# Chunked RWKV-7 recurrence in a hybrid layer: another way to the inverse of a 64x64 triangular system

**Trace summary.** How to read it: one execution, slowest core, us unless ns; L and a number is a source line. 1 busy time by engine, 2 the same in 40 slices (tenths; PEclk the granted TensorE clock), 3 DMA queues, 4 the chain that set the end, 5 groups by cost and what they waited for, 6 DMA issues and landing times. The chain is left out here.

```text
span 757.7 us, 20961 instructions; the slowest of 8 cores (747.5 to 757.7 us)
## 1 busy us (share of the span) xinstructions
PE 640.8 (85%) x9305; PEld 528.1 (70%) x9312; DVE 445.6 (59%) x667; ACT 318.0 (42%) x497; POOL 149.1 (20%) x115
## 2 busy tenths in 40 slices
PE   4999999997897969998877677686777748899997
PEld 3788788887864837775477677586667736678885
DVE  4751459372486344754975544545554359799995
ACT  5702201111276444432654334244333336487873
POOL 0212122241002010301654244233341000000000
PEclk9999999999999989999999999989988978999999
DMA  8411011024295600000010011012001019989991
GB/s 247 154 56 55 29 55 56 29 105 149 99 283 159 197 0 1 1 1 1 2 32 4 4 32 59 4 31 59 5 25 46 23 37 310 359 250 342 331 334 50
DMA packets 22553, 76.15 MB, mean 100 GB/s; under 512 B 2624, under 2 KB 3520, under 8 KB 22080
## 3 DMA queue, kind: packets, MB, share of 16 engines
q1 hardware_dynamic: 22320, 74.78, 30.6%
q10 hardware_dynamic: 144, 0.04, 0.0%
HBM read 73.24 MB, written 0.52 MB: 97 GB/s over the span
## 5 line engine op out<-in xcount | busy, mean ns | idle before, releaser
L334 PE MATMUL psum<-u,split 128*128 128x512 f32 (+1 forms) x248 | 93.2, 376 | 14.4 <-DVE u L389 11.0
L565 DVE TENSOR_TENSOR last_split<-kept,last_split 128x1024 fp32r<-128x1024 f32 x80 | 93.3, 1218 | 4.3 <-ACT last_split L560 4.3
L335 PE MATMUL psum<-u,split 128*128 128x512 f32 (+1 forms) x248 | 92.1, 371 | 0.0
L336 PE MATMUL psum<-u,split 128*128 128x512 f32 (+1 forms) x248 | 92.0, 371 | 0.0
L560 ACT ACTIVATE last_split<-kept 128x1024 fp32r<-128x1024 f32 x80 | 78.4, 1051 | 0.0
L265 POOL TENSOR_TENSOR split<-raw,split 128x1024 fp32r<-128x1024 f32 x16 | 40.4, 2526 | 132.7 <-ACT split L280 132.7
L280 ACT ACTIVATE split<-raw 128x1024 fp32r<-128x1024 f32 x16 | 17.0, 1060 | 117.8 <-PE psum L336 111.0
L334 PEld LDWEIGHTS psum<-u,split 128*128 128x128 f32 x248 | 47.2, 190 | 24.5 <-DVE u L389 11.5
L573 PE MATMUL psum<-last_split,own_split 128*128 128x512 f32 x144 | 58.3, 405 | 5.1 <-DVE own_split L2044 2.2
L1249 ACT ACTIVATE work<-psum 128x512 f32<-128x512 f32 (+1 forms) x60 | 36.6, 653 | 57.9 <-PE psum L1612 25.5
L1382 DVE TENSOR_TENSOR work<-work,psum 128x256 f32<-128x256 f32 (+1 forms) x64 | 30.5, 484 | 46.4 <-PE psum L1607 25.7
(11 more groups left out here) (300 smaller groups left out, 1387.5 us busy)
## 6 DMA issues: line engine op xcount, KB each, us to landing
kept<-w_last SPq DMA_DIRECT2D x80, 512.0 KB, 9.0
raw<-w_first SPq DMA_DIRECT2D x16, 512.0 KB, 3.2
raw<-w_own SPq DMA_DIRECT2D x12, 512.0 KB, 6.6
tiles_rk<-x SPq DMA_DIRECT2D x8, 512.0 KB, 11.5
attn_tiles<-w_own SPq DMA_DIRECT2D x6, 512.0 KB, 7.0
kept<-w SPq DMA_DIRECT2D x2, 1024.0 KB, 6.9
attn_tiles<-w_tok SPq DMA_DIRECT2D x1, 1120.0 KB, 8.9
tiles_rk<-w_own SPq DMA_DIRECT2D x2, 512.0 KB, 6.2
```

The source lines that it names most:

```text
L334: pe.matmul(out, W[:, s, 0, c, :], hi_of(U)[:, c, cols], start=c == 0, stop=False)
L335: pe.matmul(out, W[:, s, 0, c, :], lo_of(U)[:, c, cols], start=False, stop=False)
L336: last = pe.matmul(out, W[:, s, 1, c, :], hi_of(U)[:, c, cols], start=False, stop=c == KC - 1)
L565: dve.tensor_tensor(self.W[s][:, 1], self.raw[self.raw_slot(u)[0]], self.W[s][:, 0].bitcast(F32), ALU.subtract).then_inc(self.split[s], 1)
```

**Timings so far.**

| stretch of core 6, us | PE busy | DVE busy | ACT busy | POOL busy | granted clock | DMA share |
|---|---|---|---|---|---|---|
| 347 to 374, low-rank products and the first preparation | 22.34 | 19.19 | 12.66 | 13.52 | 0.87 | 0.01 |
| 441 to 469, an iteration of the recurrence | 20.51 | 14.86 | 9.73 | 8.51 | 0.88 | 0.18 |
| 469 to 497, the next one | 20.33 | 14.32 | 9.78 | 9.95 | 0.94 | 0.02 |
| 497 to 525, the next one | 21.53 | 14.31 | 9.45 | 10.00 | 0.88 | 0.11 |
| 609 to 622, the last steps of the state | 6.37 | 5.92 | 1.89 | 0 | 0.73 | 0.01 |
| 622 to 660, outputs | 30.89 | 33.21 | 23.29 | 0 | 0.87 | 0.98 |
| 660 to 700, outputs | 38.86 | 36.75 | 31.90 | 0 | 1.00 | 0.92 |

**Reference program.**

```python
w = -jax.nn.softplus(-(w0 + jnp.tanh(wl) @ w_lora_up)) - 0.5
decay = jnp.exp(-jnp.exp(w.astype(f32)))
a = jax.nn.sigmoid(a0 + al @ a_lora_up)
...
def step(state, inp):
    r_t, w_t, k_t, v_t, kk_t, a_t = inp
    sa = jnp.einsum('bhvk,bhk->bhv', state, -kk_t)
    state = (state * w_t[:, :, None, :] + sa[..., None] * (kk_t * a_t)[:, :, None, :]
             + v_t[..., None] * k_t[:, :, None, :])
    return state, jnp.einsum('bhvk,bhk->bhv', state, r_t)
```

**Patch.**

- The inverse of `it` is built by block doublings: from the strict lower triangle's 2x2 blocks (`w1`) five times `W += W^T-side product` with masks `l_4` ... `l_64`. A doubling is 16 products and 4 transposes of 128x128 (`merge_in`), a masked copy of the products by VectorE (`crossing`) beside a copy of the transposes by ScalarE (`turned`), 16 products (`merge_out`) and one add of 128x512 by VectorE (`merge`).
- The powers and their copies, the two mergers, the masks on GpSimd and the product `p_g` of 64x128 go; `outer_inverse`, `outer_keys` and an addition `keys_out` come, `addition` has half its products.
- Transposes of keys, values and the rest are 4 transposes of 128x128 instead of 16 products with a 64x64 identity.
- All products of a head pair use the four corners (rows and columns 0 to 63 and 64 to 127) of the array in turn; only `outer_inverse` and `outer_keys` use two.
- The low-rank products of decay and rate contract over their 64 rows each, rows 0 to 63 and rows 64 to 127.
- `LAST_AHEAD` is 14 instead of 10, and the kept region has 16 slots instead of 14.

```diff
-LAST_AHEAD = 10
+LAST_AHEAD = 14
...
+            def crossing(it, n):
+                wait(f"p_x{n}", it)
+                dve.tensor_tensor(by_side(X), sides(1), mask(f"l_{n}"), ALU.mult).then_inc(sem(f"x{n}"), 1)
+            def merge(it, n):
+                W = by_side(Ws[it % 2])
+                wait(f"p_z{n}", it)
+                add(W, W, sides(1), f"z{n}")
...
+            def turned(it, n):
+                wait(f"p_t{n}", it)
+                copy(T_, whole(0), f"t{n}")
...
-            def product(out, lhs, rhs, done):
-                for m in range(4):
+            def straight(out, lhs, rhs, done):
+                for i in range(8):
                     for c in range(2):
                         r = rows(c)
-                        last = pe.matmul(out[r, m], lhs[r, m], rhs[r, m], start=True, stop=True)
+                        last_ = pe.matmul(out[r, i], lhs[r, i], rhs[r, i], start=True, stop=True)
             def crossed(out, lhs, rhs, done):
                 for m in range(4):
-                    for h in range(2):
-                        for c in range(2):
-                            r, i = rows(c), 4 * h + m
-                            last = pe.matmul(out[h][side(h, c), m], lhs[r, i], rhs[r, i], start=True, stop=True)
+                    for a, b in CORNERS:
+                        last_ = pe.matmul(out[rows(b), a, m], lhs[rows(a), 2 * m + b], rhs[rows(a), 2 * m + b],
+                                          start=True, stop=True)
+            def turn(b, src, done):
+                for m in range(4):
+                    last_ = pe.transpose(PS[:, b, P * m:P * m + P], flat(src[:, 2 * m:2 * m + 2, :]), cst(A, "ident"))
...
-                    pe.matmul(PS[:, decay_bank, :], LORA[:, 0, j * P:(j + 1) * P], LOW[:, cols], start=True,
+                    pe.matmul(PS[:, decay_bank, :], LORA[rows(0), 0, j * P:(j + 1) * P], LOW[rows(0), cols], start=True,
                               stop=True).then_inc(sem("p_decay"), 1)
-                    pe.matmul(PS[:, rate_bank, :], LORA[:, 1, j * P:(j + 1) * P], LOW[:, cols], start=True,
+                    pe.matmul(PS[:, rate_bank, :], LORA[rows(1), 1, j * P:(j + 1) * P], LOW[rows(1), cols], start=True,
                               stop=True).then_inc(sem("p_rate"), 1)
...
+            def merge_in(it, n):
+                W, N = Ws[it % 2], Ns[it % 2]
+                wait(BEFORE[n], it)
+                if n == 4:
+                    wait("nr", it)
+                    wait("h", it - 1)
...
+                crossed(sides(1), N, W, f"p_x{n}")
+                turn(0, W, f"p_t{n}")
+            def merge_out(it, n):
+                wait(f"x{n}", it)
+                wait(f"t{n}", it)
+                crossed(sides(1), T_, X, f"p_z{n}")
+            def outer_keys(it):
...
+                straight(whole(6), M, H, "p_mh")
...
+            def outer_inverse(it):
+                W, Bt = Ws[it % 2], Bts[it % 2]
+                wait("b_out", it)
+                wait("z64", it)
+                straight(whole(0), W, Bt, "p_h")
```

More of the change, by code:

```diff
@@ L1150, in bc2, with flat, by_side, whole @@
         return ap.unsqueeze(1).to_broadcast([P, 2, C])
[L1152 to L1170, removed]
+    def flat(x):
+        return x.rearrange("p a b -> p (a b)")
     def eight(x, it):
         return x[:, it, :].rearrange("p (a b) -> p a b", b=C)
[L1175 to L1181, removed]
+    def by_side(x):
+        return x.rearrange("p (m s) n -> p s m n", s=2)
     IDENT8 = bc8(cst(A, "ident64"))
[L1185 to L1190, removed]
+    def whole(b):
+        return PS[:, b, :].rearrange("p (a n) -> p a n", n=C)
+    def sides(b):
+        return PS[:, b:b + 2, 0:4 * C].rearrange("p s (m n) -> p s m n", n=C)
+    NEW_LM = PS[:, 4:6, :].rearrange("p s (m x n) -> p s m x n", x=2, n=C)
+    corner = lambda k: PS[:, 6:8, C * k:C * k + C]
+    HR_OUT, MHR_OUT = (PS[:, 7, 2 * C * n:2 * C * n + 2 * C].rearrange("p (h n) -> p h n", n=C) for n in range(2))
+    BONUS = PS[:, 6, 2 * C:2 * C + OWN]
+    S_OUT, Y_OUT = (PS[:, 3, C * n:C * n + C] for n in range(2))
+    MERGES = (4, 8, 16, 32, 64)
+    BEFORE = {4: "w1", 8: "z4", 16: "z8", 32: "z16", 64: "z32"}
     def scan_steps(it):
@@ L1239, in _ @@
                         wait(n, 2 * j + 1)
+                elif kind == "turned":
+                    if u == 0:
+                        for n in ("p_decay", "p_rate"):
+                            wait(n, ITS - 1)
                 else:
@@ L1292, in _ @@
                     wait("p_q", pv)
-                    wait("pp", pv)
-                    copy(halves(eight(A8, pv)), pair(1), "qq")
+                    copy(by_side(eight(A8, pv)), sides(4), "qq")
                 if now:
-                    powers(it, "l4", "n4", L4, N4)
-                    powers(it, "l8", None, L8, None)
+                    turned(it, 16)
                 if more:
[L1299 to L1302, removed]
+                    wait("p_n", nx)
+                    copy(by_side(Ns[nx % 2]), sides(6), "nr")
                 if it == NORM_AT:
@@ L1323, in _ @@
                 if now:
[L1324 to L1332, removed]
+                    wait("p_h", it)
+                    copy(H, whole(0), "h")
+                    if own(it):
+                        own_wait("p_hr", it)
+                        copy(HR, HR_OUT, "hr")
         @block.gpsimd
@@ L1365, in _ @@
                 for f in range(2):
[L1366 to L1372, removed]
+                    last_ = pool.tensor_tensor(DGs[nx % 2][f], part(bc8(cst(A, "ident64")), f), part(W_LAST, f), ALU.mult)
+                last_.then_inc(sem("dg"), 1)
         @block.vector
@@ new lines, in scan, with keys_out, transition @@
+                last_.then_inc(sem("state"), 1)
+            def keys_out(it):
+                wait("k_out", it)
+                wait("p_mh", it)
+                add(Kts[it % 2], Kts[it % 2], whole(6), "km_out")
+            def transition(it):
+                wait("dg", it)
+                wait("p_p", it)
+                for f in range(2):
+                    last_ = dve.tensor_tensor(by_side(part(eight(D8, it), f)), by_side(DGs[it % 2][f]),
+                                              sides(4)[:, :, 2 * f:2 * f + 2], ALU.add)
+                last_.then_inc(sem("pp"), 1)
@@ L1629, in addition @@
-            def addition(it):
-                Bt, Kt, Vt = Bts[it % 2], Kts[it % 2], Vts[it % 2]
-                for k in range(0, len(units), 4):
-                    for lhs, first in ((Bt, True), (Kt, False)):
-                        for m, h, c in units[k:k + 4]:
-                            r, i = side(h, c), 4 * h + m
-                            rhs = GH[r, i, 1, :] if first else Vt[r, i, :]
-                            last = pe.matmul(pair(1)[rows(h), c, m], lhs[r, i, :], rhs, start=first, stop=not first)
-                last.then_inc(sem("p_q"), 1)
@@ new lines, in merge_out @@
+            def merge_out(it, n):
[3 more added lines that the diff above has]
+            def outer_keys(it):
+                M = Ms[it % 2]
+                wait("h", it)
+                wait("mt_out", it)
+                if it + 1 < ITS:
+                    for n in ("v_out", "k_out"):
+                        wait(n, it + 1)
+                    for n in ("rb_out", "rk_out", "bonus"):
+                        own_wait(n, it + 1)
+                straight(whole(6), M, H, "p_mh")
+                if own(it):
+                    own_wait("hr", it)
+                    own_wait("rk_out", it)
+                    for h in range(2):
+                        for c in range(2):
+                            r = rows(c)
+                            last_ = pe.matmul(MHR_OUT[r, h], M[r, 2 * OWN_M + h], HR[r, h], start=True, stop=True)
+                    last_.then_inc(sem("p_mhr"), 1)
@@ new lines, in transition, with addition @@
+            def transition(it):
+                wait("a_out", it)
+                if it + 1 < ITS:
+                    for n in ("a_out", "b_out"):
+                        wait(n, it + 1)
+                if it == ITS - 1:
+                    wait("norm", ROOT_)
+                crossed(sides(4), Ats[it % 2], H, "p_p")
+            def addition(it):
+                wait("v_out", it)
+                wait("km_out", it)
+                wait("pp", it)
+                crossed(sides(4), Kts[it % 2], Vts[it % 2], "p_q")
@@ new lines, in reading, with next_n @@
+            def reading(it):
+                At, Vt = Ats[it % 2], Vts[it % 2]
+                own_wait("rkm", it)
+                for a, b in CORNERS:
+                    pe.matmul(corner(0)[rows(b), a], At[rows(a), 2 * OWN_M + b], HR[rows(a), b], start=True, stop=True)
+                for a, b in CORNERS:
+                    last_ = pe.matmul(corner(1)[rows(b), a], Vt[rows(a), 2 * OWN_M + b], RK[rows(a), b], start=True, stop=True)
+                last_.then_inc(sem("p_y0"), 1)
+            def next_n(it):
+                wait("bh", it)
```

(60 more changed lines are left out.)

462 lines of the change are left out of this document (178 added, 284 removed).

**Estimate beforehand.** TensorE and a three-engine chain were taken to set the pace before, the chain of doublings after. Loop 24, low-rank products 3, drain -2 and loads 1 sum to 26 us, giving 733 us, 8 times in 10 between 714 and 758.

**Outcome.** Faster: a run takes 1.4% less time than it did.

The changed kernel took 749.0 us (median of 4, 747.77 to 750.83) where the kernel before, beside it, took 760.69: a ratio of 0.9861, 95% interval 0.9817 to 0.9905. So it is faster, by 11.7 us; the forecast was 26. Some runs of either kernel fall in a slower state of the chip, in which the cores of a die show a lower granted clock (one of the four before took 798.25 us); ratios leave them out, and against 759.3, the median of the other three, the gain is 10.3 us. The profiled execution took 750.83 us; its slowest core, again core 6, has a span of 749.0.

A forecast was written before the change was run, and what follows sets the result against it.

The forecast's parts named there:

- the forecast was 26: Whole kernel: gain in us, summed as 24 + 3 - 2 + 1 = 26, giving 733 us.
- a chain of doublings: Recurrence loop: the new bound, five doublings 18 us, inverse product, its copy and next start 2 to 3, plus VectorE delays.
- 2.5 to 3.5: Recurrence loop: us less per iteration, from 27.9 us between starts to 24 to 25.5.
- 24 to 25.5 us per iteration, some 24 us over the loop: Recurrence loop: expected iteration length after the change, and the total gain from it.
- the way to a slowdown: Recurrence loop: serial chain's waits lower TensorE's clock, product sets 1.1 us or more, iteration 29, time 770; slower 0.10.
- TensorE's work, 15.5 us per iteration: Recurrence loop: estimated TensorE time after the change, against 20 to 21.5 us busy before, so TensorE ceases to bind.
- A doubling, 3.6 us: Recurrence loop: product set 0.7, transposes 0.6, ScalarE's copy 0.6, product set 0.7, VectorE's add 0.7, with handovers about 3.6.
- The low-rank products, 3 us of gain: Decay and rate products: 10.7 + 9.7 us halve at most, but VectorE's 19 us lets only 3 through.
- The drain, 2 us of loss: Behind the loop: the drain grows by about 2 us.
- The loads further ahead, 1 us at most: Output stage: loads further ahead give the outputs at most 1 us.

**Why the prediction was right or wrong.**

**The direction was right, its reason only in part.** I said that TensorE's work bound the recurrence and would cease to, and that a chain of doublings would take over. In the last five of the seven intervals between starts of iterations the time fell by 14.1 us (medians of eight cores), 2.8 us each; I had 2.5 to 3.5. But TensorE's busy time fell there by only 8.2 us, from 109.9 to 101.7, at a lower clock. More came from pauses that I had not seen, in which TensorE waits for no semaphore: 19.8 us before and 2.3 after. Each ends 2.2 to 3.1 us after a packet starts on the queue that brings instructions, and an undisturbed interval has 588 matmul instructions now and had 845. That part of the gain I had for the wrong reason, and no run separates fewer instructions from less work.

**The term that failed is the loop, "24 to 25.5 us per iteration, some 24 us over the loop".** Measured, the seven intervals lost 191.4 - 182.2 = 9.2 us (means of eight cores), on the slowest core 10.7. What is missing has three parts. The 24 us count eight iterations, and the eighth lies behind the last start. The 27.9 us taken for before are the slowest core's; the mean of the cores is 191.4 / 7 = 27.3. The largest is the length after the change: 182.2 / 7 = 26.0 us, not some 24.75, about 9 us over the seven.

The main cause of that is one wait and the clock that it costs. The sum gave four doublings, from the add of the first to that of the last, 14.4 us; in an undisturbed iteration they take 18.9. I counted TensorE's sets at full clock and gave the delays of VectorE's order no number. In fact TensorE stood some 2 us ahead of the addition's products, in nearly every iteration, until VectorE had done the transition, with the second half of the doubling to blocks of 8 queued behind them, and then ran its sets at 1.0 to 1.1 us instead of 0.69. The granted clock of the last five intervals was 0.81 to 0.86; before the change it was 0.90 to 1.00. With nothing but the addition put behind that half of the doubling the kernel's ratio to the kernel before went from 0.9861 to 0.9697, the stage became 10.6 us shorter, the mean interval 24.7 us, which is what I had said, and an undisturbed iteration 22.35 us at a clock of 1.00, where the changed kernel has 24.8 at 0.86. A second experiment split the two: with the wait left in place and 30 idle products per iteration put into TensorE's waits, the clock of an undisturbed iteration was 1.00 and it took 23.7 us, the ratio 0.9746; the stage was 4.5 us shorter. So a little under half of the loss is the clock alone. I had named the clock, but as the way to a slowdown; it was there as a tax on the gain.

Two smaller things were overlooked. The new length was worked out for an undisturbed iteration, and those take 24.8 to 25.0 us, inside what I said. But every other iteration carries the work for the core's own tokens too, and those take 27.0; and the one between them, 27.5, has a pause of 1.5 to 3.4 us behind an instruction packet on every core. And the first two intervals, which have no earlier iteration's transition, addition or state steps to carry, were short before, 22.5 and 23.1 us; the new kernel's 25.7 and 24.8 us are 4.9 us longer in sum, where I had a gain in every iteration. The starts in the trace would have shown this one by one; I read only the first and the last.

**TensorE's work, 15.5 us per iteration**, was too low. At a clock of 1.00 it is 17.0 us, and 19.1 as the changed kernel runs. The list left out the sixteen products with 128 columns that begin the next inverse, 1.1 us busy at a clock of 1.00, and the transposes are 0.18 us each over the whole run, not 0.15.

**A doubling, 3.6 us**, was right where nothing else waits: from the doubling to blocks of 32 to that of 64 it is 3.7. Those of 8 and 16 take 5.7 and 5.6, the first for the wait above, the second with its sets at the lower clock and the next iteration's first products in its way. And it is no price for the whole: with the last doubling left out the last five intervals stayed at 131.5 us in sum against 131.3, since the next iteration's transposes, their copies and the state steps, which it hid, came out.

**The low-rank products, 3 us of gain**, show no such gain. Side by side the four instructions of a half tile take 1.1 us of TensorE instead of 1.7, but VectorE's order lets next to none of it through: TensorE idles 7.7 us until the first product it needs, and its clock falls. With the 128 rows put back the kernel had a ratio of 0.9854 against 0.9861, no difference that the spread would show; in the profile it took 2.7 us more up to the second start and 1.9 us less in the interval after it, 0.8 in all.

**The drain, 2 us of loss**, was not measured by itself. From the last start to the output stage it is 67.3 us before and 65.1 after; this stretch holds the eighth iteration, for which the sum had a gain of 3, so it came out 2.2 us shorter where the sum has 1. **The loads further ahead, 1 us at most**: the outputs took 136.3 and 136.5 us, nothing.

What stays open: the rest of the fill's 4.9 us. With products that nobody reads added in the fill and the first iteration, the first interval's clock rose from 0.83 to 0.96 and it gave back 1.4 us; for the second no run separates the order from the clock. And what the pauses alone cost was not varied.

**What to carry to other kernels.**

When work is taken off a bound engine, the next bound is a chain, and the order of a queue then matters more than its length: look for the product that waits for another engine and has the chain's next link behind it, and swap the two. Take a pipelined loop's iterations one by one, the fill apart, before multiplying an average. Count the instructions of small products as well as their time: here 257 fewer matmuls per iteration took off more pauses than work. TensorE's freed time is not free: count the sets behind a wait at the lower clock, and expect changes far from a place to move it through the clock.

**What the runs showed of the hardware.**

- More TensorE work made the kernel faster: 60 more product instructions in an undisturbed iteration and 0.8 to 1.1 us less, for a clock of 1.00 instead of 0.86.
- TensorE pauses within sets of products that wait for no semaphore, for up to 3.4 us. All 437 such pauses of 0.3 us or more in the seven traces end 2.15 to 3.06 us after the start of a 16,384-byte packet on the instruction queue, where waits for a semaphore end anywhere from under 0.1 to 28 us after one. There is a packet for about 256 matmuls and weight loads, 56 of them in the stage before the change and 39 after it, and not every packet has a pause. The kernel before lost 21 to 30 us of each core's recurrence to them, the changed one 4 to 7.
- Which iterations have such a pause moves when instructions are added far ahead. The tail has one on every core of the changed kernel, 65.1 us, and with products added in the fill and the first iteration, 60.8 us, none but one of 0.6 us on one core, though the tail's program is the same.
- The Trainium skill, page "Runtime: NRT & Kernel Launch", section "Instruction fetch mechanics", says that instructions are streamed in blocks of 16 KiB and that crossing a block's end is mostly hidden. The size agrees with the packets; in the kernel before the crossings were not hidden, and the measurement decides. That the late block is what holds TensorE is read from the times; no run varied it by itself.
- Two contractions over 64 rows each, on the upper and the lower half of the array, run side by side into two banks with 128 output partitions each: 1.1 us for four instructions of 512 columns that took 1.7 one after the other.
